# Split float32 products for the key queries, the cross-attention queries and four output projections, and the MoE router as one block

**Trace summary.** How to read it: one execution, slowest core, us unless ns; L and a number is a source line. 1 busy time by engine, 2 the same in 40 slices (tenths; PEclk the granted TensorE clock), 3 DMA queues, 4 the chain that set the end, 5 groups by cost and what they waited for, 6 DMA issues and landing times. The chain is left out here.

```text
span 2746.2 us, 41065 instructions
## 1 busy us (share of the span) xinstructions
PE 2520.7 (92%) x15970; PEld 1791.3 (65%) x15970; DVE 1101.2 (40%) x2331; ACT 669.1 (24%) x1249; POOL 123.9 (5%) x180
## 2 busy tenths in 40 slices
PE   8989987899999999999979799988879879998887
PEld 6658656799999999976856455444456645554443
DVE  1241979666666666653541311111136231111112
ACT  2120129544444444433211100000014111000000
POOL 1020000000000000000200000000002000000000
PEclk9999999999999999999999799999989979999999
DMA  6225420355555555556124399999963636999996
GB/s 205 99 88 189 153 79 0 117 190 188 186 183 188 191 187 183 185 177 240 64 92 193 118 427 425 428 426 427 427 245 119 245 131 269 426 426 427 425 428 278
DMA packets 130166, 650.26 MB, mean 237 GB/s; under 512 B 14180, under 2 KB 25191, under 8 KB 95591
## 3 DMA queue, kind: packets, MB, share of 16 engines
q1 hardware_dynamic: 118080, 628.19, 58.1%
q10 hardware_dynamic: 11958, 20.25, 2.2%
HBM read 642.12 MB, written 6.29 MB: 236 GB/s over the span
## 5 line engine op out<-in xcount | busy, mean ns | idle before, releaser
L3093 DVE COPY expert_hidden_T<-banks 128x256 f32<-128x256 f32 x64 | 27.2, 425 | 667.5 <-PE banks L2847 667.5
L474 PE MATMUL banks<-peer_input_high,u_high 128*128 128x256 f32 x1024 | 290.1, 283 | 4.5 <-DVE u_low L1551 4.4
L474 PE MATMUL banks<-peer_input_high,u_low 128*128 128x256 f32 x1024 | 290.6, 284 | 0.0
L474 PE MATMUL banks<-peer_input_low,u_high 128*128 128x256 f32 x1024 | 290.4, 284 | 0.0
L474 PE MATMUL banks<-weight_ring,window_rows_T 128*64 128x256 f32 x1984 | 224.7, 381 | 30.6 <-DMA weight_ring<-in_moe_w_up 26.8
L474 PEld LDWEIGHTS banks<-weight_ring,window_rows_T 128*64 128x64 f32 x1984 | 145.7, 137 | 115.6 <-DMA weight_ring<-in_moe_w_up 36.8
L474 PEld LDWEIGHTS banks<-peer_input_high,u_high 128*128 128x128 f32 x1024 | 196.8, 192 | 10.1 <-DVE u_low L1551 5.3
L1543 ACT ACTIVATE v_high<-v_of_key 128x1024 fp32r<-128x1024 f32 x128 | 135.7, 1060 | 270.4 <-PE banks L1519 270.4
L1519 PE MATMUL banks<-v_high,gated_high 128*128 128x512 f32 x512 | 200.9, 392 | 0.0
L1519 PE MATMUL banks<-v_low,gated_high 128*128 128x512 f32 x512 | 200.8, 392 | 0.0
L474 PEld LDWEIGHTS banks<-peer_input_low,u_high 128*128 128x128 f32 x1024 | 196.8, 192 | 4.8
(11 more groups left out here) (450 smaller groups left out, 3616.6 us busy)
## 6 DMA issues: line engine op xcount, KB each, us to landing
weight_ring<-in_moe_w_down SPq DMA_DIRECT2D x44, 2048.0 KB, 38.1
weight_ring<-in_moe_w_up SPq DMA_DIRECT2D x40, 2048.0 KB, 38.1
v_of_key<-in_peer_v_rows SPq DMA_DIRECT2D x128, 512.0 KB, 3.3
x<-in_peer_u_T SPq DMA_DIRECT2D x128, 512.0 KB, 4.4
more_weight_slots<-in_moe_w_up SPq DMA_DIRECT2D x24, 2048.0 KB, 34.7
weight_ring<-in_moe_w_gate SPq DMA_DIRECT2D x22, 2048.0 KB, 32.7
more_weight_slots<-in_moe_w_gate SPq DMA_DIRECT2D x22, 2048.0 KB, 36.7
gain_bias_h_T<-in_moe_w_gate SPq DMA_DIRECT2D x20, 2048.0 KB, 37.6
```

The source lines that it names most:

```text
L474: return k.nc.tensor.matmul(out, lhsT, rhs, start=start, stop=stop)
L3093: nc.vector.tensor_copy(b.hid_T[:, e % 2, :, :].rearrange("p m n -> p (m n)"), k.ps[:, TURN_BANK, 0:2 * P]).then_inc(k.turned_copied.up(), 1)
```

**Timings so far.**

- median of three executions: 2747.04 us (2746.35 to 2747.2)
- profiled execution, own time / span: 2747.87 us / 2746.2 us
- TensorE busy: 2520.7 us (92%)
- VectorE / ScalarE busy: 1101.2 us (40%) / 669.1 us (24%)
- 800 to 900 us (PEER experts): TensorE, granted clock, DMA share: 100.00 us, 1.00, 0.53
- 1489 to 1525 us (output product and norm after cross-attention, layer 0): 30.30 us, 0.98, 0.47
- 1525 to 1568 us (router, layer 0): 27.66 us, 0.70, 0.22
- 1568 to 2040 us (experts, layer 0): 433.02 us, 0.98, 0.97 (406 GB/s)

**Computes.**

```python
D_MODEL = 1024; SEQ = 256; DEPTH_2 = 2; XA_HEADS = 4; MOE_EXPERTS = 32; MOE_TOPK = 2; MOE_FF = 512
DN_ALPHA = (2 * DEPTH_2) ** 0.25

def hybrid_layer(x, ...):             # first block, one layer
    ...
    return x + peer_ffn(rms_norm(x, g_ffn), w_peer_q, sub1, sub2, peer_u, peer_v)

def peer_ffn(h, w_q, sub1, sub2, u, v):
    qry = (h @ w_q).reshape(B, S, PEER_HEADS, PEER_DKEY)       # 1024 x 2048 weights
    ...

def mem_cross_attention(x, mem, wq, wkv, wo):
    q = (x @ wq).reshape(B, S, XA_HEADS, XA_HEAD)              # 1024 x 1024 weights
    ...
    return o.reshape(B, S, D) @ wo                             # 1024 x 1024 weights

def hier_moe(x, w_group, b_group, w_expert, b_expert, w_gate, w_up, w_down):
    xf = x.reshape(-1, D)
    g_logits = (xf @ w_group).astype(jnp.float32) + b_group
    g_prob = jax.nn.softmax(g_logits, axis=-1)
    grp = jnp.argmax(g_logits, axis=-1)
    p_grp = jnp.take_along_axis(g_prob, grp[:, None], axis=-1)
    e_logits = ((xf @ w_expert).astype(jnp.float32) + b_expert).reshape(T, MOE_GROUPS, MOE_PER_GROUP)
    e_logits = jnp.take_along_axis(e_logits, grp[:, None, None], axis=1)[:, 0]
    top_v, top_i = lax.top_k(e_logits, MOE_TOPK)
    gate = (jax.nn.softmax(top_v, axis=-1) * p_grp).astype(x.dtype)
    expert = (grp[:, None] * MOE_PER_GROUP + top_i).astype(jnp.int32)
    y = grouped_experts(xf, expert, gate, w_gate, w_up, w_down)
    return y.reshape(B, S, D)

def second_block(x, mem, ...):
    h = x
    for layer in range(DEPTH_2):
        mix = mixer_ab(h, ...) if layer % 2 == 0 else mla(h, ...)   # each ends in "... @ w_out"
        h = layer_norm(DN_ALPHA * h + mix, ln1_g[layer], ln1_b[layer])
        xa = mem_cross_attention(h, mem, xa_wq[layer], xa_wkv[layer], xa_wo[layer])
        h = layer_norm(DN_ALPHA * h + xa, ln2_g[layer], ln2_b[layer])
        ff = hier_moe(h, ...)
        h = layer_norm(DN_ALPHA * h + ff, ln3_g[layer], ln3_b[layer])
    return h

def reference(...):
    return second_block(first_block(x, ...), mem_2, ...)
```

**Patch.** Split factors in seven places, one router block.

`split_features` replaces `run_products` for the key queries of PEER (four weight tiles) and for the cross-attention queries of both layers (two tiles each). `norm_and_turn` uses the same split for its output product: after the first block's mixer (ab_out), after MLA, and after cross-attention in both layers. Weights are split in pieces of two chunks (128 by 1024 elements): ScalarE makes the high part, VectorE the low part. For an output product the first weight tile is multiplied for both token tiles piece by piece, then the second tile for token tile 0 and after it for token tile 1, and only then are rows turned. The router's logits of token tile 0 are made in the norm's block, those of tile 1 at the start of the router, which is now one block with semaphores between its steps. Small loads move from ScalarE's queue to SyncE's. Only the first of the three additional weight slots is there during cross-attention, the other two come after it.

```diff
--- before.py
+++ after.py
...
+class HighLow:
+    PIECES = 4
+    def __init__(self, k, tiles, x, c):
+        self.k, self.tiles, self.x = k, tiles, x
+        self.x_high, self.x_low = (k.sb(f"inputs_{n}", [P, DC, S], F32R, ctx=c)[:, :, :] for n in ("high", "low"))
+        self.parts = [k.sb(f"weights_{n}", [P, self.PIECES, 2, 512], F32R, ctx=c) for n in ("high", "low")]
+    def raw(self, n):
+        i = n % self.PIECES
+        return self.k.stream.view(self.tiles[n // self.PIECES], DC, 512)[:, 2 * i:2 * i + 2, :]
+    def high(self, n):
+        return self.parts[0][:, n % self.PIECES, :, :]
+    def low(self, n):
+        return self.parts[1][:, n % self.PIECES, :, :]
+    def input_high(self, act, i):
+        self.k.nc.scalar.activation(self.x_high[:, 2 * i:2 * i + 2, :], self.x[:, 2 * i:2 * i + 2, :],
+                                    ACT.Copy).then_inc(self.k.inputs_high.up(), 1)
+    def input_low(self, dve, i):
+        dve.wait_ge(self.k.inputs_high.sem, self.k.inputs_high.at(i + 1))
+        self.k.nc.vector.tensor_tensor(self.x_low[:, 2 * i:2 * i + 2, :], self.x[:, 2 * i:2 * i + 2, :],
+                                       self.x_high[:, 2 * i:2 * i + 2, :],
+                                       ALU.subtract).then_inc(self.k.inputs_low.up(), 1)
+    def weight_high(self, act, n):
+        if n % self.PIECES == 0:
+            self.k.stream.wait_landed(act, self.tiles[n // self.PIECES])
+        if n >= self.PIECES:
+            act.wait_ge(self.k.products.sem, self.k.products.at(n - self.PIECES + 1))
+        self.k.nc.scalar.activation(self.high(n), self.raw(n), ACT.Copy).then_inc(self.k.weights_high.up(), 1)
+    def weight_low(self, dve, n):
+        dve.wait_ge(self.k.weights_high.sem, self.k.weights_high.at(n + 1))
+        self.k.nc.vector.tensor_tensor(self.low(n), self.raw(n), self.high(n),
+                                       ALU.subtract).then_inc(self.k.weights_low.up(), 1)
+    def terms(self, pe, n, product):
+        ch0 = 2 * (n % self.PIECES)
+        pe.wait_ge(self.k.weights_high.sem, self.k.weights_high.at(n + 1))
+        if n < self.PIECES:
+            pe.wait_ge(self.k.inputs_high.sem, self.k.inputs_high.at(n + 1))
+        for c in range(2):
+            product(self.high(n)[:, c, :], self.x_high[:, ch0 + c, :], ch0 + c == 0, False)
+        if n < self.PIECES:
+            pe.wait_ge(self.k.inputs_low.sem, self.k.inputs_low.at(n + 1))
+        for c in range(2):
+            product(self.high(n)[:, c, :], self.x_low[:, ch0 + c, :], False, False)
+        pe.wait_ge(self.k.weights_low.sem, self.k.weights_low.at(n + 1))
+        for c in range(2):
+            last = product(self.low(n)[:, c, :], self.x_high[:, ch0 + c, :], False, ch0 + c == DC - 1)
+        return last
...
+def split_features(k, first, tiles, x, out, scale=None, loads=()):
+    nc = k.nc
+    pieces = HighLow.PIECES
+    with ExitStack() as c:
+        parts = HighLow(k, [first + i for i in range(tiles)], x, c)
+        bank = lambda tile, m: k.ps[:, 4 * (tile % 2) + m, 0:S]
+        with k.stage() as block:
+            @block.sync
+            def _(sp):
+                for to, src in loads:
+                    sp.dma_start(to, src).then_inc(k.small_loaded.up(16), 16)
+                k.stream.prefetch(sp, first + tiles, first, {first + i: pieces * (i + 1) for i in range(tiles)},
+                                  pieces * tiles)
+            @block.tensor
+            def _(pe):
+                for n in range(pieces * tiles):
+                    tile = n // pieces
+                    if n % pieces == 0 and tile >= 2:
+                        pe.wait_ge(k.dve_evacuated.sem, k.dve_evacuated.at(2 * (tile - 1)))
+                        pe.wait_ge(k.act_evacuated.sem, k.act_evacuated.at(2 * (tile - 1)))
+                    def product(w, x_part, start, stop, tile=tile):
+                        for m in range(4):
+                            last = nc.tensor.matmul(bank(tile, m), w[:, m * P:(m + 1) * P], x_part, start=start,
+                                                    stop=stop)
+                        return last
+                    parts.terms(pe, n, product).then_inc(k.products.up(), 1)
+            @block.scalar
+            def _(act):
+                def copied(tile):
+                    act.wait_ge(k.products.sem, k.products.at(pieces * (tile + 1)))
+                    for m in (1, 3):
+                        nc.scalar.activation(out(4 * tile + m), bank(tile, m), ACT.Copy,
+                                             scale=1.0 if scale is None else scale).then_inc(k.act_evacuated.up(), 1)
+                for n in range(pieces * tiles):
+                    if n < pieces:
+                        parts.input_high(act, n)
+                    parts.weight_high(act, n)
+                    if n % pieces == 2 and n > pieces:
+                        copied(n // pieces - 1)
+                copied(tiles - 1)
+                if loads:
+                    act.wait_ge(k.small_loaded.sem, k.small_loaded.at(16 * len(loads)))
+            @block.vector
+            def _(dve):
+                def copied(tile):
+                    dve.wait_ge(k.products.sem, k.products.at(pieces * (tile + 1)))
+                    for m in (0, 2):
+                        ins = (nc.vector.tensor_copy(out(4 * tile + m), bank(tile, m)) if scale is None else
+                               nc.vector.tensor_scalar(out(4 * tile + m), bank(tile, m), scale, None, ALU.mult))
+                        ins.then_inc(k.dve_evacuated.up(), 1)
+                for n in range(pieces * tiles):
+                    if n < pieces:
+                        parts.input_low(dve, n)
+                    parts.weight_low(dve, n)
+                    if n % pieces == 2 and n > pieces:
+                        copied(n // pieces - 1)
+                copied(tiles - 1)
-def norm_and_turn(k, x, gb, loads, products=None, hT=None, out=None, eps=1e-5):
+def norm_and_turn(k, x, gb, loads, products=None, hT=None, out=None, logits=None, eps=1e-5):
...
         rs = k.sb("ln_rstd", [P, NT, 1], ctx=c)
         half_of = lambda tt, j: x[:, tt, j * 512:(j + 1) * 512]
+        if products:
+            xT, first = products
+            parts = HighLow(k, [first, first + 1], xT, c)
+            done = {(0, 0): 4, (1, 0): 4, (0, 1): 5, (1, 1): 6}
         with k.stage() as block:
             @block.sync
             def _(sp):
                 if products:
-                    first = products[1]
-                    k.stream.prefetch(sp, first + 2, first, {first: 3, first + 1: 4})
+                    for to, src in loads:
+                        sp.dma_start(to, src).then_inc(k.small_loaded.up(16), 16)
+                    k.stream.prefetch(sp, first + 2, first, {first: 4, first + 1: 6})
                 else:
                     k.stream.refill(sp)
                 if out is not None:
             @block.tensor
             def _(pe):
-                def projected(tt, j):
-                    xT, first = products
-                    if tt == 0:
-                        k.stream.wait_landed(pe, first + j)
-                    w = k.stream.view(first + j, DC, 512)
-                    for ch in range(DC):
-                        last = mm(k, k.ps[:, 2 * tt + j, :], xT[:, ch, tt * P:(tt + 1) * P], w[:, ch, :],
-                                  ch == 0, ch == DC - 1)
-                    last.then_inc(k.products.up(), 1)
+                def projected(n, tokens):
+                    j = n // parts.PIECES
+                    def product(w, x_part, start, stop):
+                        for tt in tokens:
+                            last = nc.tensor.matmul(k.ps[:, 2 * tt + j, :], x_part[:, tt * P:(tt + 1) * P], w,
+                                                    start=start, stop=stop)
+                        return last
+                    return parts.terms(pe, n, product)
                 def turned(tt):
                     for j in range(2):
                         last.then_inc(k.rows_turned.up(), 1)
                 if products:
-                    for tt, j in ((0, 0), (0, 1), (1, 0)):
-                        projected(tt, j)
+                    for n in range(4):
+                        projected(n, (0, 1)).then_inc(k.products.up(), 1)
+                    for tt in range(NT):
+                        for n in range(4, 8):
+                            last = projected(n, (tt,))
+                        last.then_inc(k.products.up(), 1)
                 if hT is not None:
                     turned(0)
-                if products:
-                    projected(1, 1)
-                if hT is not None:
+                    if logits:
+                        pe.wait_ge(k.act_evacuated.sem, k.act_evacuated.at(2))
+                        logits(hT, 0)
                     turned(1)
             def copied(eng, tt, j):
             @block.scalar
             def _(act):
-                for dst, src in loads:
```

(206 more changed lines are left out.)

138 lines of the change are left out of this document (71 added, 67 removed).

**Effect.** The kernel now needs 1.7% less time.

| | before | after |
|---|---|---|
| median | 2747.12 us | 2700.38 us (2698.23 to 2702.51) |
| ratio | | 0.983, 95% interval 0.9813 to 0.9847 |
| profiled execution, own time / span | 2747.87 / 2746.2 us | 2700.86 / 2699.1 us |

The account below looks back on a forecast made before the run. TensorE's plain float32 products, and in the router a chain of small dependent steps, were taken to set the pace. The terms -8 - 2x3 - 4x4 - 2x5.5 = -41 us gave 2706 us, range 2693 to 2720.

Parts of the forecast that it names:

- late starts: Split blocks begin with ScalarE's rounding, so TensorE was to start some 1.5 to 2 us later than before.
- The key queries: PEER's key queries, 128 products: from 57.3 to 46 us, with TensorE starting later; net -8 us.
- The pace of 0.12 us: Split products of 256 columns: fp32r matmuls were to start 0.12 us apart, three of them costing 0.36 us.
- the 46 us set against them: Key queries: forecast time of the split products, against 57.3 us for the 128 plain products.
- The cross-attention queries: Each cross-attention query block, 64 products: net -3 us, counted twice in the sum.
- The output products: Each of four output products, 32 products: from 27.9 to 22.4 us, net -4 us.
- The router: Per layer: half of 7.02 us of logits leaves the chain, block ends go, norm's tail grows; net -5.5 us.
- a longer tail of the norm: Norm's block: the first logits between the two turns were to lengthen its tail by about 1 us.
- The block ends: Router, per layer: the end before the counts was to save about 1.5 us, the other removed ends about 1.3.
- That the expert loop would start from full slots: Expert loop behind the router: limited by weights (DMA share 0.97), so an earlier start should carry through to the end.
- The strongest way to a slower kernel: Waits starting split blocks lower the clock to 0.70 for about 182 us of products: +78 us, 2784 us; slower 0.04.

**Why the prediction was right, and which terms were off.**

The forecast was 2706 us, a gain of 41 us: 30 us from split products less their late starts (8 for the key queries, 3 for each cross-attention query block, 4 for each output product) and 5.5 us for each router. Measured were 2700.38 us against 2747.12, a gain of 46.7 us. The mechanism was right, its sizes less so: the three query blocks gave 10.7 us of the 14 forecast, the four output products 19.0 instead of 16, the two routers 16.3 instead of 11. That the sum came within 6 us is in part luck, since the first miss offsets the second.

**The main cause** is that TensorE needs less time for three fp32r products than for one plain float32 product, where its products are the path. With the split products alone, and the slots' side effect (told below) taken away, the kernel took 2715.35 us against 2748.24 us of before, run beside it; by their lengths in the traces the seven split blocks became 29.7 us shorter. In the output product after cross-attention of layer 0 a plain product of 512 columns cost 20.84/24 = 0.87 us before, and three fp32r products cost 3 x 0.227 = 0.68 us after, as these rows show (four matmuls start every 0.91 us):

```profile
1484.46 1.07 PE L692 MATMUL banks<-weights_high,inputs_high 128*128 128x512 f32 x4
...
1485.37 1.07 PE L692 MATMUL banks<-weights_high,inputs_low 128*128 128x512 f32 x4
...
1486.28 1.07 PE L692 MATMUL banks<-weights_low,inputs_high 128*128 128x512 f32 x4
```

The Trainium skill, page "FP8 and Floating Point Precision", section "TensorE Precision Notes", says that true FP32 goes through the array in four passes. By an estimate from that rule, one pass for each of the three terms, they cost 0.75 of a plain product; the trace has 0.68/0.87 = 0.78. With one of the three terms left out the kernel took 2652.91 us in a single execution, 47.5 us less, though ScalarE and VectorE made all parts as before: TensorE sets the pace of these blocks, not the splitting.

**The second cause** is the router as one block: put alone into the kernel before it took 2732.57 us instead of 2748.96 us, 16.4 us. In the whole change 6.4 us are the first logits made in the norm's block (with both logits in the one router block the kernel took 2706.79 us instead of 2700.38 us); the other 10 us are, by subtraction, 8.3 us of removed block ends and 1.3 us of a higher granted clock in layer 1.

**The key queries** were put at -8 us and gave 6.6. The pace of 0.12 us and the late start were right (0.12 us, 1.6 us). What was missing is the half clock at the start: at a granted clock of 0.50 the first 24 matmuls took 5.3 us instead of 2.88. The 57.3 us of the plain products contain such a start (0.50 from 209 to 211 us), the 46 us set against them, 384 matmuls at full pace, did not. Another 0.6 us went at the end, where ScalarE and VectorE now copy two results each behind the last product. The forecast's own terms, 57.3 to 46 us less 1.5 to 2 us, give 9.3 to 9.8 us; it put 8 without naming a term for the rest, so that its figure came near is in part luck. The cross-attention queries show the same start (5.1 us for the first 24 matmuls in layer 0) and gave 2.3 and 1.8 us instead of 3.

**The output products** were put at -4 us each and gave 4.85 and 4.9 us after cross-attention, with the logits in the norm's tail, 5.4 us in the first mixer and 3.8 us in MLA. A term was missing. In the kernel before, the turn of token tile 0's rows stood between the products and held them up for 0.87 us (1510.58 to 1511.45 us in layer 0); now it follows the last product, where TensorE waits for VectorE's norm. From the first product to the end of the last, layer 0 took 28.6 us before, with this turn among them, and 22.1 us after; less a late start of 1.6 us that is a gain of 4.9 us. MLA gave less because of the clock: its plain products began at a granted clock of 1.00, the split ones, 1.6 us later, at 0.50, and the first piece took 4.27 us instead of 2.7. Stretches of 2 us, before and after (time, busy times, then granted clock, DMA share and GB/s):

```profile
2115.00:2117.00 2.00, 1.26 (x5) 0.68 (x4) 0.00 (x0) 0.79 (x2) 0.00 (x0) 1.00 0.05 8
```

```profile
2090.00:2092.00 2.00, 1.74 (x4) 1.45 (x5) 1.75 (x3) 2.00 (x4) 0.00 (x0) 0.50 1.02 365
```

**The router** was mis-sized most, 11 us of forecast net gain for both layers against 16.3 us in the routers alone. The forecast took 1 us a layer for a longer tail of the norm, and no row stood behind that figure. In fact the tail hardly grew: from the start of the last sum to the router's first product it took 6.86 us before and 6.92 us after in layer 0. The eight products of token tile 0 took 1.98 us there at a granted clock of 1.00, while VectorE was still normalizing, where those of token tile 1 took 3.60 us in the router at 0.50. The block ends gave more than was estimated (by subtraction 4.0 and 4.3 us a layer instead of 2.8). The last 1.3 us, in layer 1, look like chance: its sorted rows took 16.86 us before and 15.57 us after, at another granted clock, but in the kernel with the new router alone the same matmuls took 16.57 us in layer 0, where the kernel before took 15.44.

**That the expert loop would start from full slots**, so that an earlier start carries through, held as far as its length shows, which stayed within 0.4 us in layer 0. But the forecast passed over a cost that the change carries: the split needs memory, so two weight slots come later, and their 2 MB loads fall into the router. With the late slots as the only edit the kernel before took 2763.96 us instead of 2748.24 us: small loads of the router's first block landed after 12.4 and 15.3 us instead of 4.4 and 5.2, and the block's end waited 9 us for them in each layer. The Trainium skill, page "DMA: Bandwidth & Descriptors", section "Queues, rings and completion order", says that SyncE's and ScalarE's queues are rings on the same 16 engines, which take turns between them; the trace agrees that a separate queue did not protect the small loads. The new router does not pay this, since it issues the small loads ahead of the weights on one queue (4.3 and 5.9 us to landing) and waits for them only at its end; which of the two would do alone was not tried. So the parts do not add up from the kernel before: split and late slots with the old router save 13 to 15 us, the new router alone 16.4 us, and both together 46.7 us. Without the slots' wait they do: 32.9 and 16.4 us are 49.3 us, near the 46.7 given that each of these differences is uncertain by some 4 us.

**The strongest way to a slower kernel**, waits at the start of the split blocks that bring the granted clock down to 0.70 for all their products, did not come. The first products ran at 0.50 in five of the seven blocks, but in four of these (key queries, first mixer, both cross-attention queries) the plain products had begun at 0.50 as well. Only in MLA did the late start cost clock, some 1.5 us. Over whole output blocks the clock was 0.87 to 0.96 (0.93 to 0.98 before).

**What to carry to other kernels.**

Where plain float32 products are the path and ScalarE and VectorE stand idle, three fp32r products of split factors pay, less one late start for each block; look at what the engine that makes the low parts has left (in MLA's output block VectorE was busy for 14.55 of 19 us with three terms, and with two terms, at 11.76 of 12 us, it set the pace). Read a chain of short blocks for what each end waits for: a block that ends with a wait for loads becomes longer when a change elsewhere moves large transfers into it, and removing block ends is then worth more than its own rows show. When two parts of a change share memory or queues, time each one alone before adding up.

**What the runs showed of the hardware that was not expected.**

The logits of one token tile cost 1.98 us at a granted clock of 1.00 right behind a long run of matmuls, and 3.60 us at 0.50 in the next block, after turns and waits: here the short matmuls were cheaper in the tail of a busy block. How long TensorE stood idle just before did not tell by itself whether the clock fell: after 2.34 us without work it began MLA's split output product at 0.50, after 2.55 us the one behind cross-attention in layer 0 at 1.00. A 512 KB load that shares the DMA engines with two 2 MB loads issued just ahead of it on the other queue took 12 to 15 us instead of 4 to 5.
